# A two-layer decoder trunk: the token mixer of the next 128 tokens in 23 steps between the weighted sums of the current ones

## The chip, the cores and the metric

One core of one Trainium2 chip runs the whole program. Its engines are TensorE (PE in the rows; PEld is its weight load), VectorE (DVE), ScalarE (ACT), GpSimd (POOL) and SyncE (SP). The metric is the device time of one execution in microseconds, as the median of several runs. Everything is float32.

## The reference, cut to what matters

```python
x: (1, 256, 1024); DEPTH = 2; ALPHA = (2 * DEPTH) ** 0.25
for l in range(DEPTH):
    mix = token_mixer(x, w_in[l], w_moba_out[l], w_ret_out[l], w_out[l])
    x = layer_norm(ALPHA * x + mix, ln1_g[l], ln1_b[l])
    ffn = peer_ffn(x, peer_w_query[l], peer_sub_keys[l], peer_u[l], peer_v[l])
    x = layer_norm(ALPHA * x + ffn, ln2_g[l], ln2_b[l])

def token_mixer(x, ...):
    q_a, k_a, v_a, q_r, k_r, v_r, g_r, gate_a, gate_r = split(x @ w_in)   # 6656 columns
    y_a = causal_attention(rope(q_a), rope(k_a), v_a)                     # 8 heads of 64
    y_r = silu(g_r) * group_norm(retention(rotate(q_r), rotate(k_r), v_r))  # 4 heads
    return (sigmoid(gate_a) * (y_a @ w_moba_out) + sigmoid(gate_r) * (y_r @ w_ret_out)) @ w_out

def peer_ffn(x, ...):                                  # for each of 8 heads of each token
    s = (x @ w_query) @ sub_keys                       # 2 x 128 scores
    top 16 of each half, top 16 of their 256 sums -> fin_s, fin_i      # of 16384 experts
    h = gelu(x . u[fin_i]);  return sum(softmax(fin_s) * h * v[fin_i])
```

Both the attention and the retention are causal over the 256 tokens: tokens 0 to 127 depend on none of tokens 128 to 255. In peer_ffn a token depends on itself alone.

## The kernel before

The 256 tokens are two tiles of 128 (NT), one token per partition. The outer loop runs over the two layers, and in a layer the kernel handles both tiles together in two parts.

**The mixer part** (lines 404 to 607 on TensorE) computes the projections of x with w_in, attention, retention, gates and the two output products. Weights come through SP's queue in units of 2048 KB (UNITS, 20 of them in a layer, plus two halves of w_out), through a ring of two. For w_in and w_ret_out a product is three float32r products of high and low parts (`split_product`, line 432): ScalarE writes the high part of each quarter of a unit (`hi_parts`, line 725), GpSimd the low part (line 368), and x is split alike.

**The expert part** needs, for every token and head, 16 expert rows of u and v side by side. "Row" j of a head is one indirect DMA of GpSimd (line 380): 128 tokens by 8 KB, 1 MiB. There are 16 heads in a layer here, since head h of tile 0 is 0 to 7 and of tile 1 is 8 to 15; so 256 such gathers in a layer, 512 in all, into a ring of twelve slots (UV_RING). For each row VectorE takes the dot product with x (line 1124); after a group of four rows it works on small tiles (lines 1139 to 1149) with a tanh of ScalarE between (line 825); ScalarE then makes four diagonal matrices of the weights (line 833) and TensorE multiplies them with the v half of the rows into two banks (line 666, two products of 512 columns per row). When a row's two products are issued and done, its slot is free (`uv_used`), and GpSimd may issue the gather twelve rows further on. Between the groups VectorE selects the experts of the head after next in four quarters (`select_halves`, `select_pairs`, `select_final`, `select_experts`), and TensorE computes queries (line 622) and scores (line 633) of coming heads.

Each engine has its own program, executed in its written order, and semaphores join them. In the expert part ScalarE's order in the last group of a head is tanh, `final_exp` of the head after next, then the diagonals. The first gather of a layer waits for both tiles' mixer, the first norm of tile 0 and the choice of head 0; the next layer's mixer waits for the second norm. `second_norm` (lines 1161 to 1169) reads the accumulators `acc[0]` and `acc[1]`, one for each tile.

## Time and profile before

| | us |
|---|---|
| median of 3 runs | 1944.19 (1943.47 to 1945.15) |
| the profiled execution | 1942.37 |
| its span in the trace | 1940.5 |
| TensorE busy in the span | 1628.4 (84%) |
| VectorE busy | 1195.5 (62%) |
| ScalarE busy | 422.3 (22%) |
| GpSimd busy | 777.8 (40%) |
| moved by DMA | 638.32 MB, mean 329 GB/s |

The span is 1.9 us shorter than the execution it belongs to, and that execution is 1.8 us under the median. A matmul in float32 shows as two records in the trace (1024 products of line 666 are 2048 records), and a record's own duration overlaps the next one's; the length of a run of records on the timeline tells the cost, the mean of one record does not.

### The profile page before, as it was taken

What the parts mean: (1) busy time and instruction counts of PE and PEld (TensorE: products, weight loads), DVE (VectorE), ACT (ScalarE), POOL (GpSimd) and SP (SyncE); (2) the same over time, 40 slices, a digit from 0 to 9 for tenths busy, and PEclk for the clock granted to TensorE, in tenths of its full rate; (3) what the DMA queues carried; (4) which work ended last, traced back from release to release, by engine and by line L of the source; (5) the groups of instructions that cost most, each with busy time, mean ns of one, the idle gap of its engine ahead of it and who ended that gap; (6) DMA issues with size and microseconds to landing.
All of it is one profiled execution on the core that took longest, in us unless ns stands there. A gap on an engine that the chain in (4) does not pass through costs nothing.

```text
span 1940.5 us, 20989 instructions
## 1 busy us (share of the span) xinstructions
PE 1628.4 (84%) x5572; PEld 957.7 (49%) x5572; DVE 1195.5 (62%) x3185; ACT 422.3 (22%) x1094; POOL 777.8 (40%) x636
## 2 busy tenths in 40 slices
PE   6999989889886787767669999898998878887786
PEld 5789846445332333323257899464444333333332
DVE  2316257677777877776353062576777778777764
ACT  3443212111111111111034532111111111111111
POOL 5676412334333333333056764123343333433330
PEclk9999999999988999999879999999999788888888
DMA  6345419999999999999633454199999999999994
GB/s 241 131 173 221 174 65 422 420 421 421 421 418 415 399 415 417 411 412 416 266 109 131 171 223 173 54 423 420 421 421 421 420 417 411 404 416 414 417 411 203
DMA packets 82732, 638.32 MB, mean 329 GB/s; under 512 B 9137, under 2 KB 9777, under 8 KB 11313
## 3 DMA queue, kind: packets, MB, share of 16 engines
q0 software_dynamic: 73728, 536.90, 67.1%
q1 hardware_dynamic: 7584, 94.70, 13.0%
q10 hardware_dynamic: 1296, 5.32, 0.7%
q8 instruction: 48, 0.79, 0.2%
q14 instruction: 76, 0.61, 0.1%
HBM read 635.84 MB, written 1.05 MB: 328 GB/s over the span
## 4 chain that ended last, share of the span: by engine, by line
PE 37%; DMA 30%; DVE 11%; issue 10%; POOL 8%; DVEq 2%; ACT 2%; POOLq 1%; ACTq 0%; SPq 0%
DMA arena<-in_peer_uv,ints 29%; PE banks L432 18%; PE banks L666 11%; POOL arena L380 8%; DVE arena L1124 3%; PE banks L622 2%; DVEq L869 2%; PE banks L597 1%; PE banks L572 1%; PE banks L416 1%; DVE small L1110 1%; ACT diag_sb L833 1%; DVE y_sb L1103 1%; DVE y_sb L1107 1%; DMA w_ring<-in_w_in 0%
## 5 line engine op out<-in xcount | busy, mean ns | idle before, releaser
L666 PE MATMUL banks<-arena,diag_sb 128*128 128x512 f32 x2048 | 990.7, 643 | 237.5 <-ACT diag_sb L833 235.7
L380 POOL DMA_INDIRECT arena<-in_peer_uv,ints x512 | 483.2, 944 | 911.9 <-PE banks L666 786.7
L666 PEld LDWEIGHTS banks<-arena,diag_sb 128*128 128x128 f32 x2048 | 415.1, 207 | 795.1 <-issue 495.0
L1124 DVE CUSTOM_DVE_ANT_0 arena<-arena,banks 128x1024 f32<-128x1024 f32 x512 | 612.0, 1219 | 261.5 <-DMA arena<-in_peer_uv,ints 244.0
L368 POOL TENSOR_TENSOR g_lo<-w_ring,g_hi 128x1024 fp32r<-128x1024 f32 x120 | 294.4, 2459 | 213.3 <-ACT g_hi L725 213.0
L825 ACT ACTIVATE small<-small 128x4 f32<-128x4 f32 x128 | 26.4, 206 | 905.2 <-DVE small L1142 905.2
L725 ACT ACTIVATE g_hi<-w_ring 128x1024 fp32r<-128x1024 f32 x120 | 126.8, 1066 | 208.5 <-PE banks L432 201.8
L833 ACT ACTIVATE diag_sb<-const_sb,small 128x128 f32<-128x128 f32 x512 | 163.1, 389 | 31.1 <-DVE small L1149 29.6
L432 PE MATMUL banks<-g_hi,x_hi 128*128 128x512 f32 x288 | 116.5, 404 | 20.1 <-DVE x_lo L935 18.7
L622 PE MATMUL banks<-merged_sb,w_ring 128*128 128x256 f32 (+1 forms) x640 | 121.5, 348 | 2.3 <-ACT merged_sb L704 1.5
L432 PE MATMUL banks<-g_lo,x_hi 128*128 128x512 f32 x288 | 115.3, 400 | 0.0
L622 PEld LDWEIGHTS banks<-merged_sb,w_ring 128*128 128x128 f32 x640 | 105.8, 200 | 18.5 <-issue 8.1
L432 PE MATMUL banks<-g_hi,x_lo 128*128 128x512 f32 x288 | 114.8, 399 | 0.0
L432 PE MATMUL banks<-x_hi,g_hi 128*128 128x256 f32 x384 | 109.0, 284 | 1.0 <-PE banks L572 1.0
L432 PE MATMUL banks<-x_lo,g_hi 128*128 128x256 f32 x384 | 108.7, 283 | 0.0
L432 PE MATMUL banks<-x_hi,g_lo 128*128 128x256 f32 x384 | 108.7, 283 | 0.0
L432 PEld LDWEIGHTS banks<-x_hi,g_hi 128*128 128x128 f32 x384 | 73.7, 192 | 2.0 <-issue 1.8
L432 PEld LDWEIGHTS banks<-x_lo,g_hi 128*128 128x128 f32 x384 | 73.7, 192 | 0.0
L432 PEld LDWEIGHTS banks<-x_hi,g_lo 128*128 128x128 f32 x384 | 73.7, 192 | 0.0
L432 PEld LDWEIGHTS banks<-g_hi,x_hi 128*128 128x128 f32 x288 | 56.1, 195 | 34.5 <-issue 13.5
L912 DVE TENSOR_TENSOR merged_sb<-banks,const_sb 128x512 f32<-128x512 f32 x16 | 11.1, 692 | 90.7 <-PE banks L432 89.4
L432 PEld LDWEIGHTS banks<-g_hi,x_lo 128*128 128x128 f32 x288 | 56.0, 194 | 12.1
(122 smaller groups left out, 1183.7 us busy)
## 6 DMA issues: line engine op xcount, KB each, us to landing
w_ring<-in_w_in SPq DMA_DIRECT2D x26, 2048.0 KB, 7.8
w_ring<-in_peer_w_query SPq DMA_DIRECT2D x8, 2048.0 KB, 10.5
arena<-in_w_out SPq DMA_DIRECT2D x4, 2048.0 KB, 12.1
w_ring<-in_w_ret_out SPq DMA_DIRECT2D x4, 2048.0 KB, 7.7
arena<-in_peer_uv,ints POOLq DMA_INDIRECT x512, 16.0
w_ring<-in_w_moba_out SPq DMA_DIRECT2D x2, 2048.0 KB, 8.9
lnp_sb<-in_ln_g ACTq DMA_DIRECT2D x4, 512.0 KB, 8.0
lnp_sb<-in_ln_b ACTq DMA_DIRECT2D x4, 512.0 KB, 10.1
```

The costliest lines, as they stand in the source:

```text
L368: pool.tensor_tensor(lo, w, hi.bitcast(F32), ALU.subtract).then_inc(lo_done, 1)
L380: pool.indirect_dma_start(uv_rows[:, n % UV_RING, :], None, uv_flat, bass.IndirectOffsetOnAxis(ap=idx[h % IDX_BUFS][:, j:j + 1], axis=0)). ...
L416: last = pe.transpose(bank[:, c * P:(c + 1) * P], tile, ident)
L432: mm = pe.matmul(bank, x_part[a], w_part[b], start=first and n == 0, stop=last and n == 2)
L572: last = pe.matmul(bank[:, c * SEQ:(c + 1) * SEQ], w[:, k, col:col + P], yaT[:, k, :], start=(k == 0), stop=(k == 3))
L622: last = pe.matmul(banks[:, n % 2, tok], w[:, k, (hp % 4) * P:(hp % 4 + 1) * P], xT[:, k, tok], start=(k == 0), stop=(k == KD - 1))
L666: last = pe.matmul(acc[c][:, hf, :], diags[:, n % DIAGS, :], uv_rows[:, n % UV_RING, D + hf * BLK:D + (hf + 1) * BLK], start=False, stop=( ...
L725: act.activation(hi, w, ACT.Copy).then_inc(hi_done, 1)
L825: act.activation(hth[:, cols], hx[:, cols], ACT.Tanh, scale=GELU_C).then_inc(tanh_done, 1)
L833: act.activation(diags[:, n % DIAGS, :], ident, ACT.Copy, scale=wts[:, j:j + 1]).then_inc(diag_done, 1)
L869: dve.drain()
L1124: dve.tensor_tensor_reduce(out=row, in0=row, in1=x_ps, scale=1.0, scalar=0.0, op0=ALU.mult, op1=ALU.add, accum_out=hd[:, j:j + 1])
```

## The change

**Tiles.** The two layers of two tiles become a pipeline of four tile passes ("tile" 0 to 3 in the new code: tiles 0 and 1 in layer 0, then 0 and 1 in layer 1). Before the first stage the mixer of tile 0 runs alone. Then come four stages, one for each tile, of 32 slots. A slot is one group of four expert rows (4 slots to a head). In slots 1 to 23 of stages 0 to 2 each engine also runs one of 23 steps of the mixer of the next tile, written as Python generators (`mixer`). Queries, scores, selections and softmax exponentials stand at fixed slots (tables QUERY_AT, SCORE_AT, SELECT_AT, GATE_AT, EXP_AT). The layer loop is gone; the program is written out.

**Weights.** They are read once per tile, four times in all, in pieces of 1 MiB through a ring of four. A tile has 44 pieces: 36 for the mixer and 8 for the queries. The float32r splitting is gone: every product is plain float32 with 128 tokens. Eleven units (9 of w_in, 2 of w_out) multiply with 512 columns (`by_rows`, 8 products each); four gates and two units of w_ret_out give transposed results with 128 columns (`by_columns`, 32 products each).

**Buffers.** The expert ring has ten slots in place of twelve. There is one accumulator instead of two: at a stage's start ScalarE copies it to x (`acc_out`) before TensorE starts the next sums. Four banks in rotation serve everything else. ScalarE's `final_exp` stands after the diagonals and waits for `top_done`, which is given one quarter of the selection earlier.

The core of the diff:

```diff
-UV_RING = 12
+TILES = NT * DEPTH
+SLOTS = PH * N_GROUP
+HEADS = TILES * PH
+UV_RING = 10
...
+PIECE = KD * BLK // 2
+W_RING = 4
...
+MIX_PIECES = {2: (("q_a", 0), ("q_a", 1)), 3: (("k_a", 0), ("k_a", 1)), 4: (("q_r", 0), ("q_r", 1)),
+              5: (("k_r", 0), ("k_r", 1)), 7: (("v_a", 0), ("v_a", 1)), 8: (("v_r0", 0), ("v_r0", 1)),
+              10: (("v_r1", 0), ("v_r1", 1)), 11: (("g_r0", 0), ("g_r0", 1)), 12: (("g_r1", 0), ("g_r1", 1)),
+              13: (("gate_a0", 0),), 14: (("gate_a0", 1), ("gate_a1", 0)), 15: (("gate_a1", 1), ("gate_r0", 0)),
+              16: (("gate_r0", 1),), 17: (("gate_r1", 0), ("gate_r1", 1)), 18: (("moba", 0), ("moba", 1)),
+              19: (("ret0", 0), ("ret0", 1)), 20: (("ret1", 0), ("ret1", 1)), 21: (("mix0", 0), ("mix0", 1)),
+              22: (("mix1", 0), ("mix1", 1))}
...
+QUERY_AT = {3: 3, 6: 4, 11: 5, 15: 6, 19: 7, 24: 8, 25: 9, 30: 10}
+SCORE_AT = {4: 3, 7: 4, 12: 5, 16: 6, 20: 7, 25: 8, 26: 9, 31: 10}
+SELECT_AT = {4 * h - 7 + q: ((h, q),) for h in range(2, PH) for q in range(4)}
+SELECT_AT.update({0: ((1, 3),), 26: ((8, 0),), 27: ((8, 1),), 28: ((8, 2), (8, 3)), 29: ((9, 0),), 30: ((9, 1),),
+                  31: ((9, 2),)})
...
         @block.gpsimd
         def _(pool):
+            for h in range(HEADS):
+                pool.wait_ge(sel_done, h + 1)
...
+                    if n >= UV_RING:
+                        pool.wait_ge(uv_used, n - UV_RING + 1)
...
         @block.tensor
         def _(pe):
-                for h in range(HEADS):
-                    if h % PH == 0:
-                        c = h // PH
-                        for hf in range(2):
-                            pe.matmul(acc[c][:, hf, :], alpha_i, xs[:, c, hf * BLK:(hf + 1) * BLK],
-                                      start=True, stop=False)
-                    n = EARLY + 2 * h
-                    weighted_rows(h, 0)
...
+            for stage in range(TILES):
+                mix = mixer(stage + 1) if stage + 1 < TILES else iter(())
+                for slot in range(SLOTS):
+                    if slot in SCORE_AT and here(stage, SCORE_AT[slot]):
+                        score(stage * PH + SCORE_AT[slot])
+                    if slot in QUERY_AT and here(stage, QUERY_AT[slot]):
+                        query(stage * PH + QUERY_AT[slot])
+                    if slot in MIX_STEPS:
+                        next(mix, None)
+                    weighted_rows(stage * PH + slot // N_GROUP, slot % N_GROUP)
...
         @block.scalar
+                    if slot == 0 and stage:
+                        act.wait_ge(uv_used, stage * PH * NSEL)
+                        act.activation(xs[:, (stage - 1) % NT, :], acc.rearrange("p a n -> p (a n)"),
+                                       ACT.Copy).then_inc(acc_out, 1)
+                    tanh_of(head, g)
+                    diagonals(head, g)
+                    if slot in MIX_STEPS:
+                        next(mix, None)
...
+                    if slot in EXP_AT and here(stage, EXP_AT[slot]):
+                        final_exp(stage * PH + EXP_AT[slot])
...
         @block.vector
+                    if slot == 0:
+                        dve.tensor_copy(x_ps, xs[:, stage % NT, :])
+                        settle()
+                    dots(head, g)
+                    before_tanh(head, g)
+                    weights(head, g)
...
+                    if slot == 0 and stage:
+                        dve.wait_ge(acc_out, stage)
+                        second_norm(stage - 1, xs[:, (stage - 1) % NT, :])
+                    for h, quarter in SELECT_AT.get(slot, ()):
+                        if here(stage, h):
+                            select(stage * PH + h, quarter)
+                    if slot in GATE_AT and here(stage, GATE_AT[slot]):
+                        gates(stage * PH + GATE_AT[slot])
+                    if slot in MIX_STEPS:
+                        next(mix, None)
```

TensorE, before, in the expert part: a query product (w_ring) between two groups of weighted rows (arena with diag_sb).

```order
L666 MATMUL banks<-arena,diag_sb 128x512 [waits diag_done]
L666 MATMUL banks<-arena,diag_sb 128x512
L620 REGISTER_ALU [waits q_used,w_arrived1]
L622 MATMUL banks<-merged_sb,w_ring 128x256 [waits s_used]
L622 MATMUL banks<-merged_sb,w_ring 128x256 x7
L664 REGISTER_ALU
L666 MATMUL banks<-arena,diag_sb 128x512 [waits diag_done]
L666 MATMUL banks<-arena,diag_sb 128x512
```

TensorE, after, slot 8 of stage 0 (the last weighted row of slot 7, then sc and v_r0 of the next tile, then the first rows of slot 8; uv_sb holds the expert rows, kv_sb and qT_sb keys and queries of the mixer).

```order
L542 MATMUL banks<-uv_sb,diag_sb 128x512
L422 MATMUL banks<-qT_sb,kv_sb 128x128 [waits bank_used0,bank_used1]
L422 MATMUL banks<-qT_sb,kv_sb 128x128 x3
L422 MATMUL banks<-qT_sb,kv_sb 128x128 [waits bank_used1]
L422 MATMUL banks<-qT_sb,kv_sb 128x128 x3
L356 MATMUL banks<-w_ring,xT_sb 128x512 [waits w_arrived3,bank_used2]
L356 MATMUL banks<-w_ring,xT_sb 128x512 x3
L356 MATMUL banks<-w_ring,xT_sb 128x512 [waits w_arrived0]
L356 MATMUL banks<-w_ring,xT_sb 128x512 x3
L542 MATMUL banks<-uv_sb,diag_sb 128x512 [waits diag_done]
L542 MATMUL banks<-uv_sb,diag_sb 128x512
```

Mixer products now stand between two groups of weighted rows, in front of the wait for the diagonals.

ScalarE, before, last group of a head: tanh (L825), exponential of the head after next (L820, which waits for its whole selection), then the diagonals (L833).

```order
L825 ACTIVATE small<-small 128x4 [waits pre_done]
L819 REGISTER_ALU
L820 ACTIVATE small<-small 128x16 [waits sel_done]
L832 REGISTER_ALU [waits wts_done]
L833 ACTIVATE diag_sb<-const_sb,small 128x128 [waits uv_used]
```

ScalarE, after, slot 8 of stage 0 and the start of slot 9: tanh (L683), the diagonals (L691), the mixer's softmax (L600) and a copy of its bank (L571), then the exponential (L678).

```order
L683 ACTIVATE small<-small 128x4 [waits pre_done]
L691 ACTIVATE diag_sb<-const_sb,small 128x128 [waits uv_used,wts_done]
L691 ACTIVATE diag_sb<-const_sb,small 128x128 [waits uv_used] x3
L600 ACTIVATE pg_sb,small<-pg_sb,small 128x128 x4
L571 ACTIVATE kv_sb<-banks 128x512 [waits bank_full2]
L678 ACTIVATE small<-small 128x16 [waits top_done]
L683 ACTIVATE small<-small 128x4 [waits pre_done]
```

The exponential stands behind the diagonals now, and the mixer's work on ScalarE behind them too.

## Rows read from the trace of the kernel before

**Rows 1.** The page: span, busy time of two engines, DMA busy in 40 slices.
```profile
span 1940.5 us, 20989 instructions
PE 1628.4 (84%) x5572; PEld 957.7 (49%) x5572; DVE 1195.5 (62%) x3185; ACT 422.3 (22%) x1094; POOL 777.8 (40%) x636
...
DMA  6345419999999999999633454199999999999994
```

**Rows 2.** Stretches: window, us, busy of engines (instructions), granted PE clock, DMA share, GB/s.
```profile
0.00:280.80 280.80, 257.10 (x1434) 215.49 (x1434) 98.22 (x177) 100.05 (x162) 147.17 (x64) 0.99 0.44 162
280.80:958.00 677.20, 543.06 (x1336) 257.90 (x1336) 489.17 (x1395) 109.64 (x381) 241.22 (x256) 0.92 1.00 411
959.00:1252.00 293.00, 264.89 (x1450) 218.40 (x1450) 109.65 (x197) 101.36 (x165) 147.40 (x60) 0.94 0.37 134
...
350.00:900.00 550.00, 443.79 (x1028) 201.99 (x1028) 412.89 (x1189) 89.39 (x313) 203.02 (x216) 0.93 1.01 415
1330.00:1900.00 570.00, 473.26 (x1061) 214.45 (x1060) 421.73 (x1198) 92.07 (x322) 211.00 (x224) 0.90 1.01 416
```

**Rows 3.** DMA queues (packets, MB, share) and issues (KB each, median us to landing).
```profile
q0 software_dynamic: 73728, 536.90, 67.1%
q1 hardware_dynamic: 7584, 94.70, 13.0%
...
w_ring<-in_w_in SPq DMA_DIRECT2D x26, 2048.0 KB, 7.8
...
arena<-in_peer_uv,ints POOLq DMA_INDIRECT x512, 16.0
```

**Rows 4.** Timeline of PE: start us, length of the run, what, records, [idle before].
```profile
254.62 7.03 PE L597 MATMUL banks<-arena,merged_sb 128*128 128x512 f32 x16
261.95 1.09 PE L416 MATMUL banks<-const_sb,x_sb 128*128 128x128 f32 x8 [0.31 <-DVE x_sb L1045]
...
264.48 3.84 PE L622 MATMUL banks<-merged_sb,w_ring 128*128 128x128 f32 x32 [0.26 <-ACT y_sb L704]
...
289.48 6.60 PE L622 MATMUL banks<-merged_sb,w_ring 128*128 128x128 f32 x32 [0.76 <-ACT merged_sb L704]
```

**Rows 5.** Timeline of PE and ACT in the expert part, columns as in the group above.
```profile
614.66 7.13 PE L666 MATMUL banks<-arena,diag_sb 128*128 128x512 f32 x16 [2.75 <-ACT diag_sb L833]
...
624.57 0.21 ACT L825 ACTIVATE small<-small 128x4 f32<-128x4 f32 x1 [9.09 <-DVE small L1142]
...
628.42 0.31 ACT L820 ACTIVATE small<-small 128x16 f32<-128x16 f32 x1 [3.64 <-DVE ints L1114]
...
629.16 9.14 PE L666 MATMUL banks<-arena,diag_sb 128*128 128x512 f32 x16 [7.37 <-ACT diag_sb L833]
```

**Rows 6.** Timeline of DVE and POOL: last residual, first norm, choice of a head, first gather.
```profile
254.81 0.69 DVE L1033 SCALAR_TENSOR_TENSOR x_sb<-x_sb,banks 128x512 f32<-128x512 f32 x1 [5.39 <-PE banks L597]
...
260.54 1.28 DVE L1045 SCALAR_TENSOR_TENSOR x_sb<-x_sb,small,lnp_sb 128x1024 f32<-128x1024 f32 x1
...
269.52 0.29 DVE L1059 COPY y_sb<-qk_sb 128x256 f32<-128x256 f32 x1 [6.05 <-ACT qk_sb L704]
...
279.51 0.18 DVE L1114 TENSOR_TENSOR ints<-small 128x16 uint32<-128x16 f32 x1 [0.34 <-issue]
...
280.81 1.08 POOL L380 DMA_INDIRECT arena<-in_peer_uv,ints  x1 [46.22 <-issue]
```

**Rows 7.** The timeline's start on ACT, behind the first piece of weights.
```profile
12.14 1.28 ACT L725 ACT_TABLE_LOAD   x1 [12.14 <-DMA w_ring<-in_w_in]
```

**Rows 8.** Costliest groups: records, busy us, mean ns, idle before.
```profile
L666 PE MATMUL banks<-arena,diag_sb 128*128 128x512 f32 x2048 | 990.7, 643 | 237.5 <-ACT diag_sb L833 235.7
...
L1124 DVE CUSTOM_DVE_ANT_0 arena<-arena,banks 128x1024 f32<-128x1024 f32 x512 | 612.0, 1219 | 261.5 <-DMA arena<-in_peer_uv,ints 244.0
```

**Rows 9.** The chain that ended last: its last gather and the dot product after it.
```profile
1902.33 18.29 DMA arena<-in_peer_uv,ints
1920.65 1.22 DVE arena L1124
```

More of the change, by code:

```diff
@@ L133, with piece_end @@
+PIECES, FILLS = plan()
+PIECE_NO = {p: n for n, p in enumerate(PIECES)}
+FILL_NO = {f: n for n, f in enumerate(FILLS)}
+BANKS = 4
+def piece_end(n):
+    tile, unit, half = PIECES[n]
+    if unit == "query":
+        return ("q", tile * PH + half), None
+    if unit == "moba":
+        return (tile, f"br_a{half}"), None
+    if half:
+        return (tile, unit.replace("ret", "br_r")), None
+    return None, sum(h == 0 and u not in ("query", "moba") for _, u, h in PIECES[:n + 1])
 CONSTS = {}
@@ L226, in build @@
[L226 to L234 removed]
+        xT = xT_sb[:, :].rearrange("p (k s) -> p k s", s=P)
@@ new lines, in by_rows @@
+            def by_rows(tile, unit, lhs):
+                bank = start((tile, unit))
+                for half in range(2):
+                    part = piece(tile, unit, half).rearrange("p (k n) -> p k n", n=BLK)
+                    for k in range(4):
+                        last = pe.matmul(bank, lhs[:, 4 * half + k, :], part[:, k, :],
+                                         start=(half + k == 0), stop=(half == 1 and k == 3))
+                    last.then_inc(full((tile, unit)) if half else half_used, 1)
@@ new lines, in by_columns @@
+            def by_columns(tile, unit, half, fill, rhs):
+                bank = start(fill) if half == 0 else bank_of(fill)
+                part = piece(tile, unit, half).rearrange("p (k n) -> p k n", k=KD)
+                for c in range(2):
+                    o = bank[:, (2 * half + c) * P:(2 * half + c + 1) * P]
+                    for k in range(KD):
+                        last = pe.matmul(o, part[:, k, c * P:(c + 1) * P], rhs[:, k, :],
+                                         start=(k == 0), stop=(k == KD - 1))
+                last.then_inc(full(fill) if half else half_used, 1)
@@ L671, in _ @@
[L671 to L688 removed]
+                last.then_inc(full(("q", head)), 1)
```

1610 lines of the change are left out of this document (720 added, 890 removed).

## The prediction

> **What bounds the kernel now.** I read the page first: TensorE is busy 84% and VectorE 62% of the span, but the DMA line falls into two kinds of stretches, 4 to 6 tenths in slices 1 to 6 and 21 to 26, and 9 tenths elsewhere [rows 1]. So I cut the span there [rows 2]. In the mixer parts (0 to 280.8 and 959 to 1252) TensorE is busy 257.1 of 280.8 and 264.9 of 293.0 us while DMA works 0.44 and 0.37 of the time. In the expert parts DMA works 1.00 at 411 to 416 GB/s, and TensorE waits: its groups of rows stand before diagonals, and the dot products before gathers (244.0 us of idle time) [rows 8]. 512 gathers of 1.0486 MB are 536.90 of the 638 MB [rows 3]; at 416 GB/s one takes 2.52 us, a group of four 10.1 us, and TensorE needs 6.9 of them (four rows, 16 records, in 7.13 us with the overlap of the last) [rows 5]. The kernel is thus bound by TensorE for some 575 us and by DMA for the rest. The change lays the one over the other, and pays with more traffic (weights once per tile) and buffers.
>
> **The part that stays alone.** Up to the first gather only tile 0's mixer runs. TensorE's work for one tile, at the full clock: 11 units by rows, 8 products of 512 columns each; a unit costs what half of a mix of two takes, that is the 16 records of 7.03 us less the overlap, 6.9 us [rows 4]: 76 us. Six units by columns are 32 products of 128 columns, two times the 32 records of 3.84 us less overlap, 7.5 us [rows 4]: 45. w_moba_out is the same: 7.5. Some 52 transposes at 8 per 1.09 us [rows 4]: 7. Scores and small products: 8. Sum 144 us. Around it: x and the first weights land, table load, copies: 13 (the first 2 MB piece was there at 12.14 [rows 7]); slow first products 3 (my estimate); waits that nothing covers yet, since there are no weighted rows (k_r's rotation, ya, the gates): 12, my estimate between 5 and 25; residual and norm, 254.81 to 261.8: 7 [rows 6]; transposes and copies 3; two queries, the first at the low rate (6.60 and 3.84 [rows 4]), and scores 11; choice of a head, 269.52 to 279.7: 10, and 1.3 until GpSimd issues [rows 6]. First gather at 204 (195 to 220), in place of 280.8. The splitting on ScalarE and GpSimd goes; it lay beside a TensorE that was busy 92% of that stretch, so its removal itself gives little [rows 2].
>
> **The traffic.** From the first gather: 512 gathers; 176 pieces less the 39 used and 4 in the ring, 133; norm parameters 6: 651 MiB or 683 MB. At 416 GB/s [rows 2]: 1641 us. After the last gather has landed the kernel before needs 1940.5 - 1920.65 = 20 us [rows 9]; the same work follows in the new one. So with DMA never idle the span is 204 + 1641 + 20 = 1865. The rate of 416 was made with some 4% of weights in the mix, now it is 20%; I bound it by 411, the lowest of these rows (1661 us), and by as much on the other side (1621).
>
> The row says 416 GB/s over 570 us on this single core. The Trainium skill ("HBM Reference", Specifications (TRN2)) has some 358 GB/s as the effective rate of a core, its share when both cores of a pair stream. By that the traffic alone would take 1907 us and the change would cost over 200 us; the row's rate speaks against it, and the page's own figure for a core that streams alone, about 425, would give 1607.
>
> **Slots.** A slot's DMA is 10.1 us and 2.52 for each piece; its TensorE work is 6.9 and the mixer's. For example slot 8 (stage 0 and 2): 16 small products 1.9, v_r0 6.9, rows 6.9: 15.7 against 15.1 of DMA. Slots 3, 11, 15 and 19 carry a query too (3.75): 17.5 to 18.1 against 17.6. Over slots 2 to 22 I sum TensorE to 311 us (21 x 6.9 = 145; the mixer's 144 less its first and last transposes, 142; five queries with scores, 21; 3 for starts) and DMA to 84 + 41 + 2 MiB = 320 us. The two are equal within 3%. In the eleven other slots DMA is longer, 10.1 or 12.6 against 7 to 11. Stage 3 has no mixer: TensorE 245 us, DMA 335.
>
> VectorE's mean in a filled slot: dots 4 x 1.14 + 0.2, small work 1.1, a quarter of a selection 2.5 (10.2 for a head [rows 6]), mixer 2.4: about 11 of 15 us. It is in order and waits in its mixer step for TensorE's step of the same slot, so its next dots begin some 3.5 us (a rotation) behind the start of the weighted rows, and its weights are there 10 us behind it; TensorE needs them after 6.9 + 6.9 = 13.8. The cover is 4 us. ScalarE's cover is as wide.
>
> What is not covered. At slot 0 of stages 1 to 3 VectorE does the second norm (9 us) and a quarter of 4 us before the dots of slot 1: TensorE then waits some 10 us. A ring of ten at 10.1 us per slot turns in 25 us, of which a row is held about 13 (waiting for its group, 2.8 to the first product, its turn); so about 11 us of transfers stand ready, and I put DMA's idle time at 5 (0 to 10) per boundary. At slot 23 TensorE waits for the norm of slot 22 by some 5 us, inside that margin. For two engines that are both full and pass work to each other through a ring I allow 8 us per stage (0 to 25) in slots 2 to 22. Idle in all 3 x 5 + 3 x 8 = 39.
>
> A gain not in the words of the change: before, ScalarE's exponential stands ahead of the diagonals and waits 3.64 us for the selection's end, and TensorE's group then starts after 7.37 us of idle time and takes 9.14 us in place of 7.13 [rows 5]. Now it stands behind them. It is worth nothing by itself, as DMA was 1.00 busy all along [rows 2], but it gives back to the ring of ten what two slots take: landing takes 16.0 us in the median [rows 3], 5 less with two slots less, and up to 4 more.
>
> **Sum.** 204 + 1641 + 39 + 20 = 1904 of span; 1.9 us lie around it, and the median stands 1.8 above the profiled execution: 1908 us, against 1944.2, 1.9% faster. About 0.2%, 4 us, is what a measurement here can tell from no change.
>
> **Rivals.**
> *DMA never idle.* For it: DMA is 1.00 busy in the expert parts before, through gaps of TensorE of 7 us [rows 2, 5]. Against: the margins above are thinner. 1865 + 4 = 1869; with up to 15 us of idle time 1884.
>
> *TensorE becomes the bound in the filled slots, by its clock.* 311 us hold at the full clock. Before, the granted clock is 0.99 and 0.94 in the mixer parts and 0.93 and 0.90 in the expert parts [rows 2], where gaps come. At 0.90 slots 2 to 22 take 311 / 0.90 = 345, 25 over DMA's 320, three times: 204 + 1641 + 15 + 75 + 20 = 1955, with 4 around it 1959, slower. It decides from an excess of 20 us per stage, a clock of 0.915 (or 1 us of waiting per filled slot at the full clock, which would look alike). For it: the cover of 4 us in each slot hangs on VectorE, ScalarE and TensorE in strict order. Against it: the gap of 2.75 us before the run at 614.66 left it at 7.13 us, only the one of 7.37 us gave 9.14 [rows 5], and in filled slots the mixer's products stand where the gap was.
> The Trainium skill ("TensorE: Matmul & The Clock Gate", HAM oscillation) says that a kernel whose TensorE waits for transfers again and again pays the cold start each time; the row at 629.16 agrees, and by it the waits at slots 1 and 23 each cost such a start.
>
> *The ring of ten is too short.* Eleven slots of stages 0 to 2 and all 32 of stage 3, 65 slots or 16 heads, turn the ring fastest. If the head's longest gap now empties the queue for the two missing rows, 5 us per head: 80 us, 1988. It decides at 2.5 us per head. Against it stands the removed wait of ScalarE.
>
> *The mixer does not lie beside the gathers*, since each engine runs in order and one late hand-over stops all three: 3 x 144 us come back nearly whole, some 2300 us. Little speaks for it: the steps are spread so that a result is used a slot later.
>
> **How the numbers follow.** Forecast (1885 to 1935) 0.47; DMA never idle (1869 to 1884) 0.15; TensorE or hand-overs as the bound (1935 to 1975) 0.27, of which 0.08 under 1940; ring too short 0.08; no overlap 0.03. Faster 0.47 + 0.15 + 0.08 = 0.70, within 0.2% 0.06, slower 0.24. The range from 1872 to 1975 leaves out 0.03 below and some 0.14 above. The likeliest one's own is 1885 to 1935.
>
> **What would show it.** The first gather at 195 to 220; DMA share 0.97 or more at 410 to 420 GB/s from there to 20 us before the end; stages of some 445, 445, 445 and 345 us; TensorE 90% busy or more in the filled slots at a clock over 0.95. Wrong: TensorE waiting for diagonals in filled slots by over 1 us each, a DMA share under 0.93, or a rate near 400 GB/s, which would add 65 us.

## The result, and the profile after

| | before | after |
|---|---|---|
| median, us | 1943.83 (4 runs) | 1865.2 (4 runs, 1863.79 to 1866.8) |
| ratio, 95% interval | | 0.9596 [0.9579, 0.9612] |
| span of the profiled execution, us | 1940.5 | 1862.0 |

The changed kernel is 4.0% faster. Forecast was 1.9%, and the time lies under the low end of the range, 1872. The direction was right; terms of the sum were too large.

The page of the changed kernel: span, busy time, DMA's busy tenths and GB/s in 40 slices of 46.6 us (the text counts them from 0), the groups that answer to [rows 8], and the issues that answer to [rows 3].

```profile
span 1862.0 us, 19169 instructions
...
PE 1651.3 (89%) x6196; PEld 930.7 (50%) x6196; DVE 1119.5 (60%) x3162; ACT 294.0 (16%) x946; POOL 483.8 (26%) x516
...
DMA  8686999999999999999999999999999999999994
GB/s 308 236 286 214 390 421 420 421 420 420 421 421 414 403 381 421 421 421 420 420 421 420 407 382 421 421 422 405 421 420 420 421 422 363 422 421 421 421 422 206
DMA packets 102596, 733.57 MB, mean 394 GB/s; under 512 B 11360, under 2 KB 12000, under 8 KB 14304
...
L542 PE MATMUL banks<-uv_sb,diag_sb 128*128 128x512 f32 x2048 | 954.8, 621 | 172.8 <-ACT diag_sb L691 172.5
...
L977 DVE CUSTOM_DVE_ANT_0 uv_sb<-uv_sb,banks 128x1024 f32<-128x1024 f32 x512 | 610.8, 1219 | 342.3 <-DMA uv_sb<-in_peer_uv,ints 332.3
...
w_ring<-in_w SPq DMA_DIRECT2D x176, 1024.0 KB, 9.4
uv_sb<-in_peer_uv,ints POOLq DMA_INDIRECT x512, 13.7
```

The second stretch of low DMA tenths of [rows 1] is gone. DMA moves 733.57 MB in place of 638.32 and needs less time for it: from slice 5 on it stands at 420 to 422 GB/s in most slices. TensorE's idle time ahead of the diagonals fell from 237.5 to 172.8 us, and VectorE's wait for gathers grew from 244.0 to 332.3 [rows 8]. That growth is no harm; it is a wait for the resource that now bounds the kernel nearly throughout.

Stretches of the changed kernel, cut at the first gather, at the stage boundaries and at the last landing (columns as in [rows 2]):

```profile
187.00:212.00 25.00, 8.18 (x14) 3.56 (x15) 17.31 (x53) 1.88 (x7) 11.37 (x12) 0.59 0.93 375
212.00:530.00 318.00, 312.74 (x1281) 184.60 (x1280) 191.86 (x547) 54.28 (x174) 80.55 (x86) 0.99 1.01 421
530.00:617.00 87.00, 66.74 (x197) 33.37 (x196) 60.44 (x169) 13.22 (x45) 27.67 (x29) 0.90 1.01 416
617.00:677.00 60.00, 49.27 (x142) 23.94 (x141) 42.08 (x120) 10.34 (x32) 18.27 (x19) 0.94 0.94 378
677.00:972.00 295.00, 289.40 (x1199) 171.80 (x1198) 175.57 (x503) 48.46 (x157) 75.96 (x81) 1.00 1.01 421
972.00:1057.00 85.00, 64.69 (x191) 32.10 (x190) 58.90 (x166) 13.23 (x45) 26.07 (x28) 0.90 1.01 419
1057.00:1117.00 60.00, 49.12 (x143) 23.79 (x142) 42.35 (x122) 10.35 (x32) 18.80 (x20) 0.94 0.94 382
1117.00:1415.00 298.00, 297.45 (x1245) 177.76 (x1243) 181.16 (x511) 50.47 (x162) 77.66 (x83) 1.00 1.01 419
1415.00:1500.00 85.00, 64.41 (x193) 32.25 (x193) 58.35 (x163) 13.11 (x45) 26.55 (x29) 0.92 1.01 421
1500.00:1560.00 60.00, 46.60 (x143) 23.24 (x142) 48.30 (x139) 10.87 (x35) 20.99 (x22) 0.91 0.93 376
1560.00:1800.00 240.00, 202.28 (x542) 95.25 (x542) 171.71 (x488) 39.11 (x137) 88.43 (x94) 0.93 1.01 421
1800.00:1842.30 42.30, 30.12 (x63) 12.40 (x62) 22.32 (x51) 5.94 (x20) 11.24 (x12) 0.92 0.89 368
```

Read them by what each loses against 421 GB/s, that is its length times (1 - rate / 421). The filled slots (212 to 530, 677 to 972, 1117 to 1415) lose 0, 0 and 1.4 us, with TensorE busy 98 to 100% at a clock of 0.99 to 1.00. The three boundaries lose 6.1, 5.6 and 6.4. The first 25 us lose 2.7 and the last 42 us 5.3. The rest loses 1.4. Together 29 us. DMA's packets from 187.0 on hold 684.4 MB, which at 421 GB/s are 1626 us, and from the first gather (187.0) to the last landing (1842.2) there are 1655: nearly all of the stream is DMA at its rate.

The part that stands alone, on TensorE (start us, length of the run, what, records, [idle before]), and its end on GpSimd:

```profile
12.39 16.59 PE L356 MATMUL banks<-w_ring,xT_sb 128*128 128x512 f32 x32 [5.62 <-ACT xT_sb L571]
...
45.88 0.66 PE L347 MATMUL banks<-const_sb,rm_sb 128*128 128x128 f32 x4 [1.85 <-DVE rm_sb L776]
...
86.99 0.66 PE L347 MATMUL banks<-const_sb,t 128*128 128x128 f32 x4 [0.79 <-DVE t L833]
...
141.82 14.00 PE L356 MATMUL banks<-w_ring,rm_sb 128*128 128x512 f32 x32 [1.55 <-DVE rm_sb L874]
...
162.92 1.97 PE L347 MATMUL banks<-const_sb,x_sb 128*128 128x128 f32 x8 [6.88 <-DVE x_sb L899]
165.58 10.10 PE L516 MATMUL banks<-x1T_sb,w_ring 128*128 128x128 f32 x64 [0.69 <-ACT x1T_sb L571]
```

```profile
187.03 1.07 POOL L327 DMA_INDIRECT uv_sb<-in_peer_uv,ints  x1 [186.58 <-DVE ints L959]
```

The first gather stands at 187.03, where it stood at 280.81 [rows 6]. All idle time of TensorE between its first product with weights (12.39) and the end of the mixer is 1.85 + 0.79 + 1.55 = 4.2 us.

The first boundary on TensorE, the groups of slots 0 and 1 of stage 1:

```profile
642.93 7.13 PE L542 MATMUL banks<-uv_sb,diag_sb 128*128 128x512 f32 x16 [1.72 <-ACT diag_sb L691]
...
658.84 9.06 PE L542 MATMUL banks<-uv_sb,diag_sb 128*128 128x512 f32 x16 [7.90 <-ACT diag_sb L691]
```

The wait of 7.90 us stands behind the second norm and the quarter of a selection on VectorE, as forecast, and the run behind it takes 9.06 us in place of 7.13, like the pair of [rows 5].

### The profile page after: what moved, and what is told of

The parts are those of the page before. It is cut to its first block, busy times and chain, and to the rows that moved or that the text cites. A ratio compares the mean times of both kernels' runs of the same rounds, so it can differ in the third digit from the quotient of the medians.

```text
span 1862.0 us, 19169 instructions
## 1 busy us (share of the span) xinstructions
PE 1651.3 (89%) x6196; PEld 930.7 (50%) x6196; DVE 1119.5 (60%) x3162; ACT 294.0 (16%) x946; POOL 483.8 (26%) x516
## 2 busy tenths in 40 slices
DMA packets 102596, 733.57 MB, mean 394 GB/s; under 512 B 11360, under 2 KB 12000, under 8 KB 14304
## 4 chain that ended last, share of the span: by engine, by line
PE 60%; DMA 24%; DVE 8%; issue 4%; POOL 2%; ACT 1%; DVEq 1%; POOLq 0%; SPq 0%; ACTq 0%
PE banks L542 29%; DMA uv_sb<-in_peer_uv,ints 24%; PE banks L356 14%; PE banks L367 8%; PE banks L516 5%; DVE uv_sb L977 4%; POOL uv_sb L327 2%; PE banks L487 1%; PE banks L347 1%; DVEq L728 1%; ACT diag_sb L691 1%; PE banks L451 1%; PE banks L462 1%; DMA w_ring<-in_w 0%; ACT small L683 0%
## 5 line engine op out<-in xcount | busy, mean ns | idle before, releaser
L542 PE MATMUL banks<-uv_sb,diag_sb 128*128 128x512 f32 x2048 | 954.8, 621 | 172.8 <-ACT diag_sb L691 172.5
L327 POOL DMA_INDIRECT uv_sb<-in_peer_uv,ints x512 | 483.6, 944 | 1345.6 <-PE banks L542 1135.4
L977 DVE CUSTOM_DVE_ANT_0 uv_sb<-uv_sb,banks 128x1024 f32<-128x1024 f32 x512 | 610.8, 1219 | 342.3 <-DMA uv_sb<-in_peer_uv,ints 332.3
L542 PEld LDWEIGHTS banks<-uv_sb,diag_sb 128*128 128x128 f32 x2048 | 398.3, 199 | 675.8 <-issue 466.3
L356 PE MATMUL banks<-w_ring,xT_sb 128*128 128x512 f32 x576 | 255.6, 598 | 5.6 <-ACT xT_sb L571 5.6
L683 ACT ACTIVATE small<-small 128x4 f32<-128x4 f32 x128 | 26.4, 206 | 1079.3 <-DVE small L993 1079.3
L356 PEld LDWEIGHTS banks<-w_ring,xT_sb 128*128 128x128 f32 x576 | 108.3, 192 | 133.8 <-issue 127.6
L691 ACT ACTIVATE diag_sb<-const_sb,small 128x128 f32<-128x128 f32 x512 | 163.6, 390 | 29.7 <-DVE small L998 29.7
L516 PEld LDWEIGHTS banks<-x1T_sb,w_ring 128*128 128x128 f32 x1024 | 121.5, 196 | 13.5 <-issue 12.4
L516 PE MATMUL banks<-x1T_sb,w_ring 128*128 128x128 f32 x1024 | 122.1, 279 | 0.7 <-ACT x1T_sb L571 0.7
L367 PEld LDWEIGHTS banks<-xT_sb,w_ring 128*128 128x128 f32 x1024 | 116.5, 192 | 3.1 <-issue 2.9
L367 PE MATMUL banks<-xT_sb,w_ring 128*128 128x128 f32 x1024 | 117.1, 275 | 0.0
```

Source lines behind the costliest of these rows:

```text
L327: pool.indirect_dma_start(uv_rows[:, n % UV_RING, :], None, uv_flat, bass.IndirectOffsetOnAxis(ap=idx[h % 3][:, j:j + 1], axis=0)).then_in ...
L356: last = pe.matmul(bank, lhs[:, 4 * half + k, :], part[:, k, :], start=(half + k == 0), stop=(half == 1 and k == 3))
L367: last = pe.matmul(o, part[:, k, c * P:(c + 1) * P], rhs[:, k, :], start=(k == 0), stop=(k == KD - 1))
L516: last = pe.matmul(bank[:, q * P:(q + 1) * P], part[:, k, q * P:(q + 1) * P], x1T[:, k, :], start=(k == 0), stop=(k == KD - 1))
L542: last = pe.matmul(acc[:, hf, :], diags[:, n % DIAGS, :], uv_rows[:, n % UV_RING, D + hf * BLK:D + (hf + 1) * BLK], start=False, stop=(hea ...
L683: act.activation(hth[:, cols], hx[:, cols], ACT.Tanh, scale=GELU_C).then_inc(tanh_done, 1)
```

## The experiments

Twelve kernels ran. One mark serves for all of them: in slot 0 of each stage VectorE copies x once, and the starts of these copies cut a kernel into its start, three stages and a rest. The starts are read from the timeline of each.

| kernel | median, us | first copy | mean of three stages | from the fourth copy to the end |
|---|---|---|---|---|
| changed | 1865.2 | 190.1 | 441.9 | 346.2 |
| a_exp | 1875.97 | 189.1 | 444.0 | 349.1 |
| a_together | 2035.24 | 190.9 | 500.2 | 346.7 |
| a_half | 1816.0 | 190.1 | 425.9 | 345.8 |
| a_pe4 | 1887.92 | 190.2 | 449.4 | 347.6 |
| a_pe8 | 1936.1 | 190.2 | 466.1 | 347.8 |
| a_dve4 | 1880.37 | 189.9 | 447.2 | 349.8 |
| a_dve8 | 1969.4 | 190.3 | 476.2 | 348.5 |
| a_ring9 | 1878.31 | 190.1 | 444.6 | 353.2 |
| a_ring8 | 1932.47 | 190.0 | 454.8 | 378.5 |
| a_best | 1857.63 | 184.8 | 442.0 | 345.3 |
| a_r11w3 | 1863.4 | 185.7 | 442.2 | 349.4 |

The twelfth, b_exp, is an edit of the kernel before. The kernel before ran beside them at 1942.1 to 1943.6 in the median. The last column holds stage 3 and the 20 us behind the last landing. No run keeps the float32r splitting in the new kernel, and none has a ring of twelve in it, so what these two parts of the change are worth alone stays open.

**b_exp: the removed wait of ScalarE, alone, in the kernel before.**

```diff
                         tanh_of(h, g)
+                        diagonals(h, g)
                         if g == N_GROUP - 1 and h + AHEAD < HEADS:
                             final_exp(h + AHEAD)
-                        diagonals(h, g)
```

> The kernel before, with one thing changed: ScalarE's exponential of the head after next stands behind the diagonals of a head's last group instead of ahead of them. Theory (the wait of 3.64 us per head pushes TensorE's group and its releases back, and this is why the expert parts move 415 GB/s and not 421): the rate goes to 420 or 421 in both expert parts, 1.2% of 1330 us, so about 1928 us (1922 to 1934). Rival (the wait is covered by the ring of twelve and 415 GB/s is the rate of these transfers): no change, 1940 to 1948 us, still 415 GB/s.

Measured: 1940.23, ratio 0.9988 [0.9978, 0.9998]. The time is the rival's: the move is worth some 2.5 us. The rate is not the rival's 415 but the theory's 421, as the GB/s of the two pages show. First the kernel before, then b_exp:

```profile
GB/s 241 131 173 221 174 65 422 420 421 421 421 418 415 399 415 417 411 412 416 266 109 131 171 223 173 54 423 420 421 421 421 420 417 411 404 416 414 417 411 203
```

```profile
GB/s 241 131 172 222 174 59 419 420 421 421 421 421 421 400 423 421 421 421 421 235 109 131 171 223 173 56 421 421 421 421 421 422 421 408 422 421 421 412 407 182
```

Slices 11 to 18 of the kernel before stand between 399 and 418 GB/s, those of b_exp at 421 or more in all but one (400). Yet the span is only 1.5 us shorter. Where the gain went shows at the end. The last 35 us of the gathers in slices of 0.875 us, from 1890, first before, then b_exp:

```profile
GB/s 375 431 440 412 440 412 403 431 440 421 431 384 431 440 421 431 403 403 431 421 421 421 393 440 440 412 375 140 47 28 28 19 28 28 9 0 0 0 0 0
```

```profile
GB/s 440 431 440 384 440 403 440 431 384 440 412 440 431 403 421 440 384 440 421 412 421 412 187 103 19 28 28 28 28 28 19 28 19 0 0 0 0 0 0 0
```

In b_exp the full rate ends 5 slices, 4.4 us, earlier. Behind it both kernels have a tail of slices at 19 to 28 GB/s (b_exp has nine of them, the kernel before five, with one of 47 ahead and one of 9 behind), and the last gather lands at 1919.1 in place of 1920.6. A sixteenth of 421 GB/s is 26. DMA's busy share in the middle of b_exp's tail says the same (columns as in [rows 2]):

```profile
1912.00:1918.00 6.00, 5.93 (x10) 2.60 (x11) 3.44 (x6) 0.89 (x4) 0.00 (x0) 0.72 0.06 26
```

A share of 0.06 is one engine of sixteen that never rests, and the 8 KB packets of the trace stand there one behind the other, each of 0.31 us, where 16 overlap at the full rate. So at the end one engine at a time works on, while the others are through, and a gather is complete only with it. The lag grows on the way. Each gather has 16 landing records in the trace, and the last of them stands behind their median by 1.2 us for the gathers of b_exp that land between 1250 and 1300, and by 10.2 us between 1800 and 1850. In the kernel before, with its dips, it stays at 5.7 to 6.0 us from 1550 on. A mean rate that dips once per head then costs little, as the share that lags goes on through the dip. Which engine lags, and whether it is always the same one, the trace doesn't tell. The Trainium skill ("DMA: Bandwidth & Descriptors", iDMA fabric — 4 AXI ports for 8 engines, asymmetric across TPBs) says of a bulk load that it goes at the pace of its slowest engine; the tail agrees with that.

**a_exp: the same move undone in the changed kernel.**

```diff
-                act.wait_ge(top_done, head + 1)
+                act.wait_ge(sel_done, head + 1)
...
+                    if slot % N_GROUP == 0 and slot and here(stage, slot // N_GROUP + 1):
+                        final_exp(stage * PH + slot // N_GROUP + 1)
...
-                    if slot in EXP_AT and here(stage, EXP_AT[slot]):
-                        final_exp(stage * PH + EXP_AT[slot])
+                    if slot == 0:
+                        final_exp(stage * PH + 1)
```

> The changed kernel with the exponential put back ahead of the diagonals, waiting for the end of the selection as before, once per head. Theory (a ring of ten has some 5 us less to give than one of twelve, so the wait of 3.6 us per head is felt where DMA is the only bound): 1 to 3 us in each of the 16 heads without mixer work, little in the filled slots, 1880 to 1915 us. Rival (the cover is wide enough in either order): 1863 to 1870 us.

Measured: 1875.97, ratio 0.9657 [0.9641, 0.9673] against 0.9596 of the changed kernel: 11 us slower. That is under the low end of the first expectation by 4 us, and 6 us over the second. Stage 3 (columns as in [rows 2]; the changed kernel has 421 there) shows the dips:

```profile
1560.00:1800.00 240.00, 199.22 (x554) 96.67 (x553) 173.38 (x500) 38.95 (x138) 87.31 (x93) 0.91 1.01 413
```

So in the changed kernel, with its ring of ten, the position of the exponential is worth some four times what it is in the kernel before, with its ring of twelve. The remark of the prediction that the removed wait gives back to the ring part of what two rows take fits this; the two kernels differ in more than the ring, so that the ring is the reason isn't shown.

**a_together: all 23 steps in one slot.** Of tile 1's to 3's mixers nothing is spread any more.

```diff
-                    if slot in MIX_STEPS:
-                        next(mix, None)
+                    if slot == 23:
+                        for _ in mix:
+                            pass
```

> The changed kernel with all 23 steps of the next tile's mixer run one after the other in slot 23 instead of one per slot; the work is the same. Theory of the shared floor (both engines need about the same time in the filled slots, and the mixer brings its own 36 MiB of weights, 90 us of DMA): in a block of about 146 us DMA has 36 pieces and 10 rows, 46 x 2.49 = 115 us, so it idles for 30 to 45 us per stage, 90 to 135 in all: 1955 to 2000 us. Rival (everything that TensorE does for the mixer was hidden and comes back whole): 3 x 146 = 438 more, 2300 us.

Measured: 2035.24, ratio 1.0468 [1.0451, 1.0486], 35 us over the first expectation and far under the rival. Its stages take 500.2 us, 58 more than the changed kernel's. While the mixer runs in slot 23 no row of the ring becomes free, so GpSimd issues no gather for 165 us:

```profile
614.45 0.94 POOL L328 DMA_INDIRECT uv_sb<-in_peer_uv,ints  x1 [165.09 <-PE banks L543]
```

DMA is left with the weights and moves 214 to 286 GB/s between 500 and 620 us. The kernel is 4.7% slower than the kernel before: the spreading of the steps is worth 170 us, over twice what the change gains.

**a_half: half of the weight traffic.** Its output is not the reference's, since tiles 1 to 3 compute with pieces of which only the first half was loaded.

```diff
+                part = PIECE if tile == 0 else PIECE // 2
-                sp.dma_start(w_ring[:, n % W_RING * PIECE:(n % W_RING + 1) * PIECE],
+                sp.dma_start(w_ring[:, n % W_RING * PIECE:n % W_RING * PIECE + part],
```

> The changed kernel, where for tiles 1 to 3 only the first half of each weight piece is loaded (the other half keeps old bytes, so the result is not the reference's): 66 MiB less. Theory that TensorE stands right behind DMA in slots 2 to 22 (311 us against 318): only 5 to 10 us per stage can be won there, plus the few queries: 1830 to 1855 us. Rival (DMA alone sets the time and TensorE has room): 66 x 2.49 = 164 us less, 1701 us.

Measured: 1816.0, ratio 0.9348 [0.9332, 0.9364], 49 us less, and 14 under the expectation, which had put TensorE higher. The DMA time saved would be 55 us per stage (164 in three), and 16 come. The filled slots show what stands behind DMA (columns as before):

```profile
212.00:530.00 318.00, 316.35 (x1299) 187.00 (x1297) 195.37 (x555) 54.23 (x174) 84.84 (x90) 1.00 0.96 375
```

TensorE is busy 316.35 of 318 us and DMA runs at 375 GB/s. In the light slots DMA is still the one that is full:

```profile
560.00:625.00 65.00, 54.41 (x150) 25.58 (x148) 48.76 (x143) 11.48 (x36) 25.76 (x28) 0.95 1.01 421
```

So the stage of 425.9 us is TensorE's own length in the filled slots and DMA's in the light ones, waits at the boundary included. I call it TensorE's floor of a stage; it lies 16 under the 441.9 that DMA sets.

**a_pe8 and a_pe4: more work on TensorE.** Products with a table of zeros are added in each filled slot, so the result stays the same; a_pe4 has 4 in place of 8.

```diff
+                    if slot in MIX_STEPS and stage + 1 < TILES:
+                        for _ in range(8):
+                            pe.matmul(acc[:, 0, 0:P], alpha_i, mask[:, 0:P], start=False, stop=False)
```

> The changed kernel with eight more products of 128 columns, against a table of zeros, on TensorE in each of the 23 filled slots of stages 0 to 2; 8 of them are worth 1.9 us by the rate of the queries' records (32 in 3.84 us, and 3.75 without the overlap of the last, at half the bytes per product, two of them to one record pair), 1.88 us as 8 records of 0.235. Theory (TensorE stands just behind DMA in the filled slots: 311 us of work against 318 measured, so 7 us per stage are free and the rest counts): 23 x 1.9 = 43 us per stage, 36 of them beyond the cover, three times 108 and less whatever waits they fall into: 1865 + 80 to 110 = 1945 to 1975. Rival (TensorE waits in the filled slots for hand-overs of VectorE, and the products fall into these waits): 1865 to 1885.

> The changed kernel with four added products of 128 columns in each of the 23 filled slots, half of a_pe8: 0.94 us per slot, 21.6 us per stage. Eight gave stages 24 us longer for 43 us of work, so 19 us per stage were free. Theory (a free margin of 19 us, then everything counts): 3 us per stage, 1865 + 8 = 1873, within 1868 to 1880. Rival (every product costs a share, 24 of 43, whatever the margin): half of 71, 1900.

Measured: 1936.1, ratio 0.9963 [0.9949, 0.9978], and 1887.92, ratio 0.9724 [0.9711, 0.9737]: 71 and 23 us slower than the changed kernel. Both expectations missed: eight came out 9 us under its range, and four 8 us above its range. One number explains both. To TensorE's 425.9 us of a_half add 43 or 21.6 us of added products: 469 and 447.5; the stages take 466.1 and 449.4. A stage takes the longer of two lengths, DMA's 441.9 or TensorE's floor of 425.9 plus what is added, within 3 us in both runs. In a_pe8 TensorE is the bound outright:

```profile
212.00:530.00 318.00, 318.00 (x1536) 207.57 (x1535) 174.92 (x499) 51.48 (x164) 72.73 (x78) 1.00 0.97 387
```

**a_dve8 and a_dve4: more work on VectorE.** The statistics go to a spare small tile; a_dve4 has 4 in place of 8.

```diff
+                    if slot in MIX_STEPS and stage + 1 < TILES:
+                        for _ in range(8):
+                            dve.bn_stats(pad[:, 0:6], const("decay")[:, 0:BLK])
+                            settle()
                     dots(head, g)
```

> The changed kernel with eight more statistics of 0.69 us over a constant block, each with its drain, on VectorE ahead of the dot products of each of the 23 filled slots: about 6 us per slot. VectorE was busy 185 of 310 us there, so 9 of 15 us per slot; with this it is 15 of 15. Theory (the cover worked out in the prediction, 4 us between VectorE's weights and TensorE's need of them, is all there is): 2 us per slot come through, 21 x 2 x 3 = 126 us: 1990. Rival (the hand-overs have far more room than that, since the ring lets VectorE run ahead, and so they cost nothing in the changed kernel): 1865 to 1885.

> The changed kernel with four more statistics of 0.69 us with drains on VectorE in each of the 23 filled slots, half of a_dve8: 3.1 us per slot. Eight (6.1 us) made a stage 34 us longer, 1.5 us per slot, so the cover is 4.6 us if it has an edge. Theory (a cover with an edge at 4 to 4.6 us): 1865 to 1872. Rival (no edge, each microsecond costs a share of 0.25): 1900 to 1917.

Measured: 1969.4, ratio 1.0127 [1.011, 1.0144], and 1880.37, ratio 0.968 [0.9667, 0.9693]. The added work of a_dve8 is 6.1 us per slot (its group in the trace: 382.7 us busy and 40.6 of idle time ahead, over 69 slots). It comes through with 34.3 us per stage, 1.5 per slot, so the cover is some 4.6 us; counted from TensorE's floor of 425.9 it is 2.2 per slot, and the cover 3.9. The 4 of the prediction is close, but the 1990 expected from it is 21 us too high. The cover has no sharp edge either: a_dve4 with 3.1 us per slot loses 5.3 us per stage, which puts it 8 us above its expectation's range and 20 under the rival's. TensorE is idle for 9% of the filled slots in a_dve8, and VectorE is busy 88%:

```profile
212.00:530.00 318.00, 290.62 (x1214) 174.77 (x1213) 279.87 (x650) 49.71 (x161) 73.40 (x78) 0.96 0.94 381
```

**a_ring8 and a_ring9: a shorter ring of gathers,** of 8 rows and of 9.

```diff
-UV_RING = 10
+UV_RING = 8
```

> The changed kernel with a ring of eight rows for the gathers in place of ten, nothing else. Theory (a ring of ten has margin left: a row is held some 13 us and eight turn in 20 us at the rate of the light slots): the waits of about 10 us at the three boundaries now show whole, 5 us more each, and 1 to 2 us per head in the light slots: 1865 + 15 + 16 x 1.5 = 1890 to 1910. Rival (the ring has so much margin that two rows less are nothing but at the boundaries): 1870 to 1880. Second rival (the ring is what keeps DMA full, 5 us per head and two rows): 1940 or more.

> The changed kernel with nine rows in the gathers' ring. Eight gave 1932.5, 67 above ten. Theory (a threshold lies just under ten: a light slot of 10.1 us turns nine rows in 22.7 us, and what a row is held for plus the transfer's 10 to 14 us is about that): less than a third of the 67, mostly at boundaries: 1870 to 1885. Rival (each row taken away costs the same, 33 us, so the ring of ten is not enough either, and an eleventh row would gain as much): 1895 to 1905.

Measured: 1932.47, ratio 0.9936 [0.9913, 0.996], and 1878.31, ratio 0.9664 [0.9648, 0.9681]. Eight rows cost 67 us, nine 13. For eight I had expected 25 to 45 us, too little, and the second rival (75 or more) too much; for nine the expected threshold holds. Much of the cost sits in the light slots: stage 3 alone takes 32.3 us more with eight rows, 4.0 per head, and 7.0 more with nine. So the third of the prediction's rivals (two rows less, 5 us per head) has about the right price for the step from ten to eight. That it does not fall due between twelve and ten no run shows outright; an eleventh row gains nothing (a_r11w3 below). Stage 3 with eight rows:

```profile
1560.00:1800.00 240.00, 185.91 (x523) 90.07 (x521) 164.29 (x472) 36.75 (x128) 81.57 (x86) 0.92 0.95 377
```

**a_best: two edits meant to gain.**

```diff
-SELECT_AT.update({0: ((1, 3),), ...
+SELECT_AT.update({1: ((1, 3), (2, 0)), ...
...
-            act.wait_ge(w_in[1], 16)
+            first = mixer(0)
+            next(first)
             act.dma_start(const_sb[:, P:], consts[:, P:]).then_inc(tables_in, 16)
-            for _ in mixer(0):
+            for _ in first:
```

> The changed kernel with two edits meant to gain. First, the quarter of a head's selection that VectorE does in slot 0 of a stage, behind the second norm and ahead of the dot products of slot 1, moves to slot 1, behind those dot products: it takes 3.4 us of the idle time of 16 us that TensorE shows at each boundary. Second, the first step of tile 0's mixer on ScalarE no longer stands behind the second piece of weights. Theory (DMA stands still at the boundaries because TensorE's group is late there): up to 3 x 3.4 = 10 us and 1 to 3 us at the start: 1852 to 1860. Rival (the boundary's dips come from something else, such as the ring's rows that are held while the norm is waited for, or the gain there is taken back by a later choice of the head): 1862 to 1867.

Measured: 1857.63, ratio 0.9556 [0.954, 0.9572], 8 us under the changed kernel and the fastest that gives the reference's result. The sum came as expected, its parts did not. The start gives 5.3 us: the table load no longer stands behind a transfer. On ScalarE, first in the changed kernel, then in a_best:

```profile
9.96 1.28 ACT L571 ACT_TABLE_LOAD   x1 [9.96 <-DMA w_ring<-in_w]
```

```profile
1.19 1.28 ACT L571 ACT_TABLE_LOAD   x1 [1.19 <-PEq L1103]
```

The boundaries give nothing: 442.0 us per stage against 441.9, and 0.9 us in the rest. TensorE's wait at the first boundary fell from 7.90 to 4.58 us, and the rate around the second and the third boundary rose:

```profile
1050.00:1120.00 70.00, 56.77 (x156) 27.27 (x157) 51.15 (x147) 11.83 (x37) 21.42 (x23) 0.93 0.95 388
1490.00:1560.00 70.00, 53.53 (x158) 26.35 (x158) 56.62 (x165) 12.35 (x40) 24.52 (x26) 0.93 0.94 382
```

```profile
1050.00:1120.00 70.00, 62.77 (x194) 31.84 (x193) 53.18 (x149) 11.95 (x37) 22.82 (x24) 0.94 1.00 407
1490.00:1560.00 70.00, 58.96 (x179) 29.32 (x178) 56.23 (x156) 11.27 (x36) 24.72 (x26) 0.93 0.99 396
```

That is 407 GB/s in place of 388 and 396 in place of 382, together some 5 us of transfers moved ahead. Yet the stages are no shorter, and from the first gather to the last landing a_best takes 1654.5 us where the changed kernel takes 1655.2.

**a_r11w3: one row moved from the weights' ring to the gathers'**, on top of a_best.

```diff
-UV_RING = 10
+UV_RING = 11
-W_RING = 4
+W_RING = 3
```

> The two edits of a_best (which alone gave 1857.6), and one row of 1 MiB moved from the ring of the weights (4 to 3 pieces) to the ring of the gathers (10 to 11 rows); the memory holds no more. Two rows less (a_ring8) cost 67 us, 12.9 in each of stages 0 to 2 and 32.3 in stage 3. Theory (in the changed kernel the ring is long enough in the slots and too short only at the three boundaries, where DMA still loses some 5 us each): up to 15 us, 1842 to 1852. Rival (the ring of the weights at 3 pieces starves the mixer: a piece is in use for 1.9 to 3.7 us and takes 9.4 us to land, so with 3 of them TensorE waits in the part that stands alone and in the filled slots): 1865 to 1900. Second rival (nothing is left to gain, DMA being full but for what VectorE's norm holds up): 1855 to 1860.

Measured: 1863.4, ratio 0.9588 [0.9575, 0.9602], 6 us slower than a_best. The theory (1842 to 1852) missed, and the time lies between the two rivals: the start takes 1 us more than in a_best, the stages the same, and the rest 4 us more. The weights' ring of three and the eleventh row were changed together; that each is worth nothing in the stages is the simplest reading, and in stage 3, which has no mixer, the eleventh row gains nothing. The ends of the streams tell why a longer ring stops paying. The last 40 us around the last landing in slices of 1 us, of the changed kernel, a_r11w3 and a_ring9:

```profile
GB/s 401 442 410 434 410 401 442 418 442 401 426 426 418 401 410 434 426 434 401 426 418 418 418 393 451 418 442 393 426 385 254 82 41 25 25 16 0 0 0 0
```

```profile
GB/s 426 410 459 410 434 410 418 434 426 410 426 410 426 418 410 426 442 410 410 418 426 426 418 426 410 442 164 57 41 33 25 25 25 16 0 0 0 0 0 0
```

```profile
GB/s 401 426 369 442 377 369 418 352 385 377 369 442 426 410 418 442 426 418 426 418 442 410 369 328 418 279 279 410 393 426 434 164 66 0 0 0 0 0 0 0
```

Behind the full rate the changed kernel has 5 slices at 82 to 16 GB/s, a_r11w3 seven at 57 to 16, and a_ring9, whose DMA had run dry in between (279 GB/s in two slices), has one at 66. The more steadily the queues are full, the further the slow share falls behind; idle time lets it catch up. The landing records show it on the way too: in a_ring9 the last of a gather's 16 stands 5.8 us behind the median between 950 and 1000, and 1.3 us behind the second boundary, between 1100 and 1150. So bytes that the other engines move earlier, in a_best at the boundaries and in a_r11w3, don't bring the end forward as long as one share paces the stream. No run changed how transfers are shared out, so the cause of the lag stays open.

## Why the prediction missed

By the terms of its sum:

| term | forecast | measured |
|---|---|---|
| first gather | 204 (195 to 220) | 187.0 |
| the bytes at DMA's rate | 1641 (683 MB at 416 GB/s) | 1626 (684 MB at 421) |
| idle time of DMA | 39 | 29 |
| after the last landing | 20 | 19.8 |
| around the span, and to the median | 4 | 3.2 |
| sum | 1908 | 1865 |

The overlap itself came as told: from 187.0 to 1842.3 DMA's share is 1.00 at 413 GB/s, and the stages take 442.6, 441.5 and 441.6 us by their copies of x. What failed are sizes.

**The rate** failed: at 421 GB/s the forecast's bytes take 1622 us, 19 less. The stream held 1.8 MB more than I had counted, 4 us, so the term was 15 us too large. I took the mean of a window, 416 GB/s [rows 2], as what DMA can do and bounded it by rows of the same kind. The page of the kernel before, quoted under b_exp, has 420 to 423 in eleven of its slices; the mean had the dips of each head in it. Then I added idle time to a rate that already held some. The bound "by as much on the other side" (1621) held it. That a fifth of the traffic is now weights did nothing to the rate. The Trainium skill ("HBM Reference", Specifications (TRN2)) puts a core that streams alone at about 425 GB/s; the 421 measured agrees, and the share of 358 that speaks against the change does not show on this single core.

**The first gather** failed too, by 17 us, and by 8 against the low end of 195. Step by step from the rows: start of the products 12.4 (13 forecast); slow first products 16.59 in place of 14.0, 2.6 (3); waits that nothing covers 4.2 (12, between 5 and 25); TensorE's work from there to the end of the mixer at 155.8, 137 (144; by lines the units by rows are 77 for 76, the units by columns with w_moba_out 51 for 52.5, transposes and small products 12 for 15, and some 3 are overlap); norm to 162.92, 7.1 (7); transposes and queries to 175.7, 12.8 (14); choice and issue to 187.0, 11.4 (11.3). So two terms carry it: waits taken at three times what they are, as the order of the steps leaves TensorE the next projection to do while VectorE and ScalarE work on the last, and a sum for TensorE whose small terms were rounded up.

**Idle time** was 10 us too large, and came that near only by luck. The boundaries lose 6.1, 5.6 and 6.4 us, 5 (0 to 10) forecast, with the mechanism as told; when a_best shortened TensorE's wait there, the rate around the boundary rose. The 8 us per stage for "two engines that are both full" do not exist: the three filled stretches lose 1.4 us. The 8 us at the start and the end of the stream (2.7 and 5.3), its ramp and the tail of the slow share, were not in the sum.

**Slots.** TensorE was forecast at 311 us in the slots 2 to 22, DMA at 320. On the timeline of a_half, from the end of slot 1's rows to the end of slot 22's, TensorE takes 306, 300 and 306 us in the three stages with 0.3 us of idle time in each, so it was costed too dear here too, by 5 to 11 us. In the changed kernel the same slots take 312, 307 and 307 us with 4.2, 5.9 and 0.8 of TensorE's idle time: both engines are nearly full there, as forecast. The clock stood at 0.99 to 1.00 there, as was argued from [rows 5] (the mixer's products stand where the gap was), and the rival of a clock of 0.90 fell: its condition, TensorE waiting in the filled slots, did not come about. The cover of 4 us on VectorE was measured as 3.9 to 4.6.

**The rivals.** DMA never idle, at 0.15, was the nearest with 1869 to 1884. It was still too high, as the rate and the first gather were common to all cases; so the range, which let only the idle time vary at its low end, was too narrow there. Its low end should have been 195 + 1621 + 20 + 4 = 1840 by my own bounds. The wait of ScalarE was "worth nothing by itself": b_exp agrees nearly (2.5 us); in the changed kernel it is 11 us. The ring's price of two rows, 5 us per head, was near for the step from ten rows to eight (32.3 us for 8 heads, 4 each), and nothing like it shows at ten.

## What to carry over

A rate for a new kernel's stream is read from slices in which nothing else shows, not from the mean of a window; idle time is then counted once, and the ends of the stream have their own terms. When a new overlap makes two resources nearly full, find the length of a stage on each alone (half of the traffic, some added products): the stage then took the longer of the two within 3 us in both runs that tried it, and an allowance for "both are full" was not needed. The bounds that stand in the working have to reach the range: two terms that all cases share moved the time by 32 us together here.

## What was not expected of the hardware

With 1 MiB gathers by GpSimd and 1 MiB pieces by SP mixed, one core took in 421 GB/s over stretches of 300 us, while TensorE read its float32 operands at 98 to 100% busy; neither slowed the other measurably (16 records of 512 columns take 7.03 us in both kernels). A stream that has been full for long ends with a tail of 5 to 8 us in which the rate falls to a sixteenth (16 to 33 GB/s, share 0.06) and one engine works on; after idle time (a_ring9) the tail is one slice of 1 us. So DMA's share at the boundaries can rise from 0.94 to 0.99 (a_best) and leave the end where it was.
